# Fewer, contiguous parameter loads with transposes on TensorE in the setup of a two-layer decoder trunk

## The diff under test

The loads of gm_ln_b, gm_ln_g and glu_b go into rows of one tile PA, those of lam_re, lam_im (twice, side by side) and ssm_d into rows of one tile LT, each row contiguous in DRAM. log_step is broadcast whole to 128 partitions. c_re and c_im are loaded as 128 rows of 64, twice side by side, four loads each in place of 16. All of them write the layer's key. `setup_layer` transposes PA, LT and the C tiles on TensorE in float32 and copies the columns from PSUM to where they were loaded before; the halving of lng and glub is done in those copies. The bfloat16 cast and transposes of C go away. Each layer has 23 loads on its key, where it had 53 (lng and glub had keys of their own).

```diff
@@ loads, for each layer l @@
-            P.dma(... out=lnb_col, in_=gm_ln_b[l].rearrange("h d -> d h") ...), writes=[SK], q=QS[qi[0] % 2])
-            P.dma(... out=lng[l][:], in_=gm_ln_g[l].rearrange("h d -> d h") ...), writes=["lng%d" % l])
-            P.dma(... out=glub[l][:], in_=glu_b[l].rearrange("(c p) -> p c", p=128) ...), writes=["glub%d" % l])
+            qdma(lambda e, l=l, a=I_["PA"]: e.dma_start(out=a[0:4, :], in_=dr["gm_ln_b"][l]), SK)
+            qdma(lambda e, l=l, a=I_["PA"]: e.dma_start(out=a[4:8, :], in_=dr["gm_ln_g"][l]), SK)
+            qdma(lambda e, l=l, a=I_["PA"]: e.dma_start(out=a[8:10, :], in_=dr["glu_b"][l].rearrange("(c p) -> c p", p=128)), SK)
+            for o in range(2):
+                qdma(lambda e, l=l, o=o, a=I_["LT"]: e.dma_start(out=a[0:16, o * 64:(o + 1) * 64], in_=dr["ssm_lam_re"][l]), SK)
+                qdma(lambda e, l=l, o=o, a=I_["LT"]: e.dma_start(out=a[16:32, o * 64:(o + 1) * 64], in_=dr["ssm_lam_im"][l]), SK)
+            qdma(lambda e, l=l, a=I_["LT"]: e.dma_start(out=a[32:48, :].rearrange("g (s c) -> g s c", s=8),
+                                                      in_=dr["ssm_d"][l].rearrange("(g o c) -> g o c", o=1, c=16).to_broadcast([16, 8, 16])), SK)
+            qdma(lambda e, l=l, a=I_["L16"]: e.dma_start(out=a, in_=dr["ssm_log_step"][l].rearrange("(o g) -> o g", o=1).to_broadcast([128, 16])), SK)
             for gl in range(2):
-                P.dma(... lre[rs_, :] <- ssm_lam_re[l] "(gp gl) p -> gl p gp" ...)
-                P.dma(... lim[rs_, :] <- ssm_lam_im[l] "(gp gl) p -> gl p gp" ...)
-                P.dma(... lst[rs_, :] <- ssm_log_step[l] "(o gp gl) -> gl o gp", to_broadcast([64, 8]) ...)
...
-                for nm, key in (("ssm_c_re", "Ctr"), ("ssm_c_im", "Cti")):
-                    for gp in range(8):
-                        P.dma(... out=a[gp * 16:(gp + 1) * 16, gl * 64:(gl + 1) * 64], in_=dr[nm][l, 2 * gp + gl, :, :]), ...)
-            for s in range(8):
-                P.dma(... out=dcol[s * 16:(s + 1) * 16, :], in_=ssm_d[l].rearrange("(g c) -> c g", c=16) ...)
+            for nm, key in (("ssm_c_re", "CTr"), ("ssm_c_im", "CTi")):
+                for t in range(2):
+                    for o in range(2):
+                        qdma(lambda e, l=l, t=t, o=o, nm=nm, a=I_[key]: e.dma_start(
+                            out=a[:, t * 128 + o * 64: t * 128 + (o + 1) * 64], in_=dr[nm][l].rearrange("(t gi) c p -> t (gi c) p", t=2)[t]), SK)
@@ setup_layer(l) @@
+            pf, pfk = nf()
+            P.op("pe", ... e.transpose(pf[:, 0:10], I_["PA"][0:10, :], identf[0:10, 0:10]), reads=RK + ["identf"], writes=[pfk])
+            P.op("dve", ... e.tensor_copy(out=lnb_col, in_=pf[:, 0:4]), reads=[pfk], writes=[K])
+            P.op("dve", ... e.tensor_scalar_mul(out=lng[l][:], in0=pf[:, 4:8], scalar1=0.5), reads=[pfk], writes=["lng%d" % l])
+            P.op("dve", ... e.tensor_scalar_mul(out=glub[l][:], in0=pf[:, 8:10], scalar1=0.5), reads=[pfk], writes=["glub%d" % l])
+            pf2, pfk2 = nf()
+            P.op("pe", ... e.transpose(pf2[:, 0:48], I_["LT"][0:48, :], identf[0:48, 0:48]), reads=RK + ["identf"], writes=[pfk2])
+            for gl in range(2):
+                P.op("dve", ... e.tensor_copy(out=lre[rs_, :], in_=pf2[rs_, gl:16:2]), reads=[pfk2], writes=[K])
+                P.op("dve", ... e.tensor_copy(out=lim[rs_, :], in_=pf2[rs_, 16 + gl:32:2]), reads=[pfk2], writes=[K])
+                P.op("dve", ... e.tensor_copy(out=lst[rs_, :], in_=I_["L16"][rs_, gl:16:2]), reads=RK, writes=[K])
+            P.op("dve", ... e.tensor_copy(out=dcol, in_=pf2[:, 32:48]), reads=[pfk2], writes=[K])
...
-            for key, dst in (("Ctr", Cre), ("Cti", Cim)):
-                P.op("dve", ... e.tensor_copy(out=Ctb, in_=src), reads=RK, writes=[K])
-                P.op("pe", ... e.transpose(pb[:, 0:128], Ctb, identb[:]), reads=[K, "identb"], writes=[pbk])
-                P.op("dve", ... e.tensor_copy(out=dst, in_=pb[:, 0:128]), reads=[pbk], writes=[K])
+            for key, dst in (("CTr", Cre), ("CTi", Cim)):
+                for t in range(2):
+                    P.op("pe", ... e.transpose(pfc[:, 0:128], I_[key][:, t * 128:(t + 1) * 128], identf[:]), reads=RK + ["identf"], writes=[pfck])
+                    for gl in range(2):
+                        P.op("dve", ... e.tensor_copy(out=dst[rs_, :] (groups 4t to 4t+3), in_=pfc[rs_, 0:128] (groups of parity gl)), reads=[pfck], writes=[K])
```

More of the change, by code:

```diff
@@ L386, in build_program, with qdma @@
         qi = [0]
+        def qdma(fn, SK):
+            P.dma(fn, writes=[SK], q=QS[qi[0] % 2])
+            qi[0] += 1
         for l in range(DEPTH):
@@ L389, in build_program @@
             SK = "sin%d" % l
-            I_["wraw"] = tmp32(512); I_["bs_bc"] = tmp32(512); I_["lnb_col"] = tmp32(4)
-            I_["lre"] = tmp32(8); I_["lim"] = tmp32(8); I_["lst"] = tmp32(8)
-            I_["Bre"] = tmp32(128); I_["Bim"] = tmp32(128); I_["Ctr"] = tmp32(128); I_["Cti"] = tmp32(128); I_["dcol"] = tmp32(16)
+            I_["wraw"] = tmp32(512); I_["bs_bc"] = tmp32(512)
+            I_["PA"] = tmp32(128); I_["LT"] = tmp32(128); I_["L16"] = tmp32(16)
+            I_["Bre"] = tmp32(128); I_["Bim"] = tmp32(128); I_["CTr"] = tmp32(256); I_["CTi"] = tmp32(256)
@@ L393, in build_program @@
             INP.append(I_)
[L394 to L398, removed]
@@ L399, in build_program @@
-            qi[0] += 1
-            P.dma(lambda e, l=l: e.dma_start(out=lng[l][:], in_=dr["gm_ln_g"][l].rearrange("h d -> d h"), allow_slow_non_contiguous=True), writes=["lng%d" % l])
-            P.dma(lambda e, l=l: e.dma_start(out=gluw[l][:], in_=dr["glu_w"][l].rearrange("(k p) n -> p k n", p=128)), writes=["gluw%d" % l], q="pool")
-            P.dma(lambda e, l=l: e.dma_start(out=glub[l][:], in_=dr["glu_b"][l].rearrange("(c p) -> p c", p=128), allow_slow_non_contiguous=True), writes=["glub%d" % l])
+            qdma(lambda e, l=l, a=I_["wraw"]: e.dma_start(out=a.rearrange("p (h s) -> p h s", h=4), in_=dr["gm_w_s"][l].rearrange("h t s -> t h s")), SK)
@@ new lines, in build_program @@
+            qdma(lambda e, l=l, a=I_["bs_bc"]: e.dma_start(out=a, in_=dr["gm_b_s"][l].rearrange("(o h) d -> o (h d)", o=1).to_broadcast([128, 512])), SK)
+            qdma(lambda e, l=l, a=I_["PA"]: e.dma_start(out=a[0:4, :], in_=dr["gm_ln_b"][l]), SK)
+            qdma(lambda e, l=l, a=I_["PA"]: e.dma_start(out=a[4:8, :], in_=dr["gm_ln_g"][l]), SK)
+            qdma(lambda e, l=l, a=I_["PA"]: e.dma_start(out=a[8:10, :], in_=dr["glu_b"][l].rearrange("(c p) -> c p", p=128)), SK)
+            P.dma(lambda e, l=l: e.dma_start(out=gluw[l][:], in_=dr["glu_w"][l].rearrange("(k p) n -> p k n", p=128)), writes=["gluw%d" % l], q="pool")
@@ L403, in build_program @@
+            qdma(lambda e, l=l, a=I_["L16"]: e.dma_start(out=a, in_=dr["ssm_log_step"][l].rearrange("(o g) -> o g", o=1).to_broadcast([128, 16])), SK)
             for gl in range(2):
                 rs_ = slice(gl * 64, (gl + 1) * 64)
-                P.dma(lambda e, l=l, gl=gl, rs_=rs_, a=I_["lre"]: e.dma_start(out=a[rs_, :], in_=dr["ssm_lam_re"][l].rearrange("(gp gl) p -> gl p gp", gl=2)[gl],
-                                                                        allow_slow_non_contiguous=True), writes=[SK], q=QS[qi[0] % 2])
@@ L407, in build_program @@
[L407 to L418, removed]
@@ L419, in build_program @@
-                qi[0] += 1
-                for nm, key in (("ssm_c_re", "Ctr"), ("ssm_c_im", "Cti")):
-                    for gp in range(8):
-                        P.dma(lambda e, l=l, gl=gl, gp=gp, nm=nm, a=I_[key]: e.dma_start(out=a[gp * 16:(gp + 1) * 16, gl * 64:(gl + 1) * 64], in_=dr[nm][l, 2 * gp + gl, :, :]),
-                              writes=[SK], q=QS[qi[0] % 2])
-                        qi[0] += 1
-            for s in range(8):
-                P.dma(lambda e, l=l, s=s, a=I_["dcol"]: e.dma_start(out=a[s * 16:(s + 1) * 16, :], in_=dr["ssm_d"][l].rearrange("(g c) -> c g", c=16),
-                                                            allow_slow_non_contiguous=True), writes=[SK], q=QS[qi[0] % 2])
-                qi[0] += 1
+                qdma(lambda e, l=l, gl=gl, rs_=rs_, a=I_["Bre"]: e.dma_start(out=a[rs_, :].rearrange("p (g c) -> p g c", g=8),
+                                                                       in_=dr["ssm_b_re"][l].rearrange("(gp gl) p c -> gl p gp c", gl=2)[gl]), SK)
@@ new lines, in build_program @@
+                qdma(lambda e, l=l, gl=gl, rs_=rs_, a=I_["Bim"]: e.dma_start(out=a[rs_, :].rearrange("p (g c) -> p g c", g=8),
+                                                                       in_=dr["ssm_b_im"][l].rearrange("(gp gl) p c -> gl p gp c", gl=2)[gl]), SK)
+            for nm, key in (("ssm_c_re", "CTr"), ("ssm_c_im", "CTi")):
[3 more added lines that the diff above has]
+                            out=a[:, t * 128 + o * 64: t * 128 + (o + 1) * 64], in_=dr[nm][l].rearrange("(t gi) c p -> t (gi c) p", t=2)[t]), SK)
```

(31 more changed lines are left out.)

## What the kernel has to compute

```python
for layer in range(2):
    z = x @ w_in[layer]                      # (16, 2048, 1024) @ (1024, 2560)
    u_a, v_a, g_a, x_b, g_b, q_x, g_x = split(z)
    # A: LayerNorm of v per head (gm_ln_g, gm_ln_b), causal mix in chunks of 128
    y_a = gelu(u_a) * (tril(gm_w_s) @ LN(gelu(v_a)) + gm_b_s)
    # B: 16 groups x 64 complex states, 16 channels a group
    step    = exp(log_step)                  # (16,)
    lam_bar = exp((lam_re + 1j*lam_im) * step)           # (16, 64)
    b_bar   = ((lam_bar - 1) / lam) * (b_re + 1j*b_im)   # (16, 64, 16)
    h_t     = lam_bar * h_{t-1} + b_bar @ x_b[t]
    y       = gelu(real((c_re + 1j*c_im) @ h) + d * x_b)
    y_b     = y * sigmoid(y @ glu_w + glu_b)
    # X: cross-attention into 256 memory tokens
    y_x = attention(q_x, mem @ w_k, mem @ w_v)
    out = concat(y_a*silu(g_a), y_b*silu(g_b), y_x*silu(g_x)) @ w_out
    x = LN(alpha * x + out) * ln_g + ln_b
```

## Baseline

| What | Value |
|---|---|
| time, median of 2 runs | 2884.78 us (2880.72 to 2888.83) |
| the profiled execution: its own time | 2878.16 us |
| the profiled execution: span of its slowest core | 2876.6 us |
| spans of the 8 cores | 2864.2 to 2876.6 us |
| busy: TensorE / VectorE / ScalarE / GpSimd | 1585.7 / 1229.0 / 791.8 / 269.3 us |
| chain that ended last: TensorE / VectorE / ScalarE / DMA / issue | 34 / 24 / 14 / 11 / 11% of the span |

### Its profile

How to read it: one execution, slowest core, us unless ns; L and a number is a source line. 1 busy time by engine, 2 the same in 40 slices (tenths; PEclk the granted TensorE clock), 3 DMA queues, 4 the chain that set the end, 5 groups by cost and what they waited for, 6 DMA issues and landing times.

```text
span 2876.6 us, 31380 instructions; the slowest of 8 cores (2864.2 to 2876.6 us)
## 1 busy us (share of the span) xinstructions
PE 1585.7 (55%) x10510; PEld 908.3 (32%) x10510; DVE 1229.0 (43%) x2491; ACT 791.8 (28%) x1111; POOL 269.3 (9%) x276
## 2 busy tenths in 40 slices
PE   0000111767575757575767585856575757575764
PEld 0000000434243434343434253433343434343431
DVE  0000660335244445454545435453636363636364
ACT  0000000342424232323232333333232324232322
POOL 2000000001100020102000201010101010101000
PEclk9999855777677777777777776777777777777777
DMA  9000106113410362234103613251225142412000
GB/s 112 4 10 2 44 15 183 15 18 50 73 23 23 59 118 45 59 52 67 27 18 59 124 25 95 30 81 15 44 30 122 26 103 30 70 19 45 1 30 30
DMA packets 183151, 143.36 MB, mean 50 GB/s; under 512 B 122960, under 2 KB 158032, under 8 KB 180432
## 3 DMA queue, kind: packets, MB, share of 16 engines
q0 software_dynamic: 144032, 65.94, 19.7%
q1 hardware_dynamic: 29280, 74.60, 7.7%
q10 hardware_dynamic: 9680, 0.81, 0.3%
HBM read 184.17 MB, written 23.08 MB: 72 GB/s over the span
## 4 chain that ended last, share of the span: by engine, by line
PE 34%; DVE 24%; ACT 14%; DMA 11%; issue 11%; POOL 3%; DVEq 1%; ACTq 0%; POOLq 0%; SPq 0%
PE psf L835 8%; PE psf L925 5%; PE psf L739 4%; PE psf L901 3%; PE psf L761 3%; ACT arP L642 3%; PE psf L769 3%; ACT arX L647 3%; DVE stc L930 2%; PE psf L816 2%; DVE st L743 2%; PE psf L822 2%; DMA x_tok<-ssm_c_im 2%; DMA x_tok<-ssm_c_re 2%; DVE x_bf L866 2%
## 5 line engine op out<-in xcount | busy, mean ns | idle before, releaser
L769 PE MATMUL psf<-arX,win 128*128 128x512 bf16 x1024 | 261.4, 405 | 51.9 <-ACT arU L642 28.6
L835 PE MATMUL psf<-xbT,zu 128*128 128x64 bf16 x2048 | 240.4, 295 | 77.3 <-ACT xbT L647 77.3
L761 PE MATMUL psf<-arX,win 128*128 128x512 bf16 x1024 | 268.5, 412 | 9.4 <-DVE acc_t L927 9.4
L835 PEld LDWEIGHTS psf<-xbT,zu 128*128 128x128 bf16 x2048 | 236.3, 125 | 84.7 <-issue 84.7
L925 PE MATMUL psf<-wout,yT 128*128 128x512 bf16 x1024 | 246.3, 405 | 4.2 <-DVE yT L827 4.2
L743 DVE BATCH_NORM_STATS2 st<-arX 128x6 f32<-128x128 bf16 x256 | 75.3, 294 | 287.0 <-ACT arX L642 265.5
L825 DVE RECIPROCAL arR<-psf 128x512 f32<-128x512 f32 x32 | 107.4, 3357 | 191.3 <-PE psf L822 116.2
L769 PEld LDWEIGHTS psf<-arX,win 128*128 128x128 bf16 x1024 | 102.9, 103 | 199.4 <-issue 96.5
L446 PE MATMUL psb<-identb,x_bf 128*128 128x128 bf16 x8 | 1.2, 302 | 285.7 <-DVE x_bf L441 285.7
L739 PE MATMUL psf<-win,arX 128*128 128x512 bf16 x512 | 148.4, 461 | 16.0 <-ACT arX L647 16.0
L925 PEld LDWEIGHTS psf<-wout,yT 128*128 128x128 bf16 x1024 | 106.1, 104 | 138.6 <-issue 34.5
(11 more groups left out here) (180 smaller groups left out, 2486.8 us busy)
## 6 DMA issues: line engine op xcount, KB each, us to landing
win<-w_in POOLq DMA_DIRECT2D x96, 256.0 KB, 5.5
wout<-w_out POOLq DMA_DIRECT2D x32, 512.0 KB, 6.2
x_tok<-x SPq DMA_DIRECT2D x32, 512.0 KB, 13.4
out<-x_tok SPq DMA_DIRECT2D x32, 512.0 KB, 2.9
win<-w_in POOLq DMA_DIRECT2D x8, 1024.0 KB, 11.6
win<-w_in POOLq DMA_DIRECT2D x16, 512.0 KB, 10.9
wsz<-sc_ws SPq DMA_DIRECT2D x8, 1024.0 KB, 8.3
ez<-sc_ez SPq DMA_DIRECT2D x8, 1024.0 KB, 7.1
```

Of the source, the lines that this page charges most:

```text
L761: P.op("pe", lambda e, pf=pf, kt=kt, col0=col0: e.matmul(pf[:, :], lhsT=win[:, kt, col0:col0 + 128], rhs=xT[:, kt, :], start=(kt == 0), st ...
L769: P.op("pe", lambda e, pf=pf, kt=kt, col0=col0: e.matmul(pf[:, :], lhsT=win[:, kt, col0:col0 + 128], rhs=xT[:, kt, :], start=(kt == 0), st ...
L835: P.op("pe", lambda e, pf=pf, gl=gl, s=s, c=c: e.matmul(pf[:, gl * J:(gl + 1) * J], lhsT=zu[:, gl, 112 - 16 * s:240 - 16 * s], rhs=xbT[:, ...
```

## Forecast, written ahead of the run

The prediction took a chain of small same-key loads, not bytes or an engine, as the bound before the setup: 122 us earlier less 10 given back is 112, so 2885 - 112 = 2773 us, range 2750 to 2797.

## Timing with the edit

Faster: a run takes 4.2% less time than it did.

The changed kernel took 2763.33 us (median of 11 runs, 2759.05 to 2784.10), the kernel before 2885.51 us (median of 10). The ratio is 0.9575, 95% interval 0.9547 to 0.9603: 122 us less. The profiled execution took 2764.04 us, its slowest core (core 5) 2762.5 us.

A forecast was written before the change was run, and what follows sets the result against it.

The forecast's parts named there:

- nothing but a chain of landings: Small loads before the setup: same-key loads each wait for the previous landing, 53 a layer, 1.5 to 8 us each.
- priced link by link: Layer 1's 23 remaining loads: 6 + 14 + 3 + 9 + 16 = 48 us, where the layer took 112.
- layer 0 ends near 101 us: Layer 0's small loads, begun under the weight loads, end near 101 us instead of 159.
- The first seven loads: Layer 0's first seven loads, under the weight loads, gain little and should again end near 68 us.
- the other sixteen: Layer 0's remaining sixteen loads after the first seven, claimed to cost about 33 us.
- the added copies and float32 transposes give back 10 us: In the setup: some twelve more VectorE copies and six float32 transposes per layer, about 5 us a layer, 10 in all.
- everything behind the setup moves forward whole: All work after the setup, the w_out load too, waits for it and keeps the whole gain.
- The way to the other side: Small loads: C loads and L16 broadcast some 5 us each, layer 0 throttled longer; about 50 us gain, 2835 us.
- 112 were forecast: Whole kernel: net gain of 122 - 10 = 112 us, from 2885 to 2773 us.
- the earlier start: Start of the setup, claimed at about 150 us, some 122 us earlier.

## Afterwards

### Why the prediction was right

The main cause of the 122 us: the small parameter loads stand in one chain, each waiting until the one before it has landed, nothing else runs meanwhile, and the change cuts the chain from 53 to 23 links a layer. The last load lands at 140.6 us instead of 271.4. With the waits between these loads taken away and not one load changed, the kernel before dropped from 2886.76 to 2724.01 us.

- That nothing but a chain of landings, each load waiting for the one before, bounds the stage of the small loads. Shown: in layer 1's stretch of 111.9 us the DMA engines were 7% busy and the compute engines idle, and removing the waits alone moved the first setup operation from 271.6 to 111.5 us. The Trainium skill ("DMA: Bandwidth & Descriptors", Anatomy of one DMA) gives a DMA a fixed part of about 2.0 us, mostly the confirmation that the last byte has landed; it states this for GpSimd's path. The traces agree that most of a small load's time does not depend on its size, on the SyncE and ScalarE queues with a smaller number: 1.53 us for 4 KB and 1.63 us for 32 KB. What fills that time, no run here shows.
- That the chain survives the change and is to be priced link by link: eight C loads of about 2 us, eight short loads into PA and LT at 1.8, log_step at an estimated 3, layer 1 in 48 us. Measured: 47.8 us; C 1.8 each with its gap, PA and LT 1.3 to 1.8, log_step 2.72. wraw and the bias took 3.96 and 4.77 us where 3.2 was put; the short loads and C, a little under their prices, made up for it.
- That layer 0 ends near 101 us. It ended at 92.8: here lies the size that was off. The first seven loads were put at 68 us, on the ground that the weight loads slow whatever runs beside them, and they had landed by 63.6; the other sixteen were put at 33 us and took 29. So the start moved by 131 us on the slowest core, not by 122; the average over the eight cores is 126.
- That the added copies and float32 transposes give back 10 us. Measured: 9.9 (171.1 to 181.0 us). They are on the path because the setup is one dependent sequence: a transpose waits for the copies before it.
- That everything behind the setup moves forward whole. Nearly: from the first w_out load on, the slowest core took 2433.9 us before and 2440.9 after, 7 us more. From the setup's last ScalarE operation on, the eight cores spread over 2431.8 to 2440.4 us before and 2434.0 to 2441.9 after, on average 2 us more, so most of the 7 us is a difference between cores.
- The way to the other side, wide C loads and a 128-fold broadcast of log_step at 5 us each, did not come: 128 rows of 256 bytes landed in 1.6 to 1.9 us, the broadcast in 2.72.

The sum in the end: 131 us earlier, 10 given back, 7 more behind the setup make 114 us between the two profiled spans (2876.6 to 2762.5), and 122 between the medians, since the profiled execution of before, 2878.16 us, lay 7 us under its median of 2885.51 and that of after on its own. 112 were forecast: the earlier start was worth more than the forecast, and the 7 us behind the setup took most of that back.

Which part of the change did it: the C loads alone, 32 made into 8 a layer with 256-byte rows in both forms, brought the kernel to 2822.60 us (63 us less); everything but the C loads brought it to 2832.64 (51 less). In layer 1's chain, which became 64.1 us shorter, fewer links (C, ssm_d, one of two log_step loads) account for about 59 us and shorter ones (log_step, lam) for about 10; other loads took 4.6 back. So shorter links are the smaller part. Where no load waits for another, the changed kernel was still about 30 us faster than the kernel before, 2691.75 against 2720.93 us, with 46 loads for 106 and 9,608 packets on the two queues of small loads for 21,680; which of the two counts matters there was not separated.

### What to carry to other kernels

Where loads wait for one another through a shared key, count the links and price each with a landing from the trace; bytes and DMA share do not give its length (here the DMA engines were 7% busy). Before loads are merged, ask whether they have to wait at all: here, dropping the waits between loads that write different places brought 161 us without touching a load, and merging them brought 122. The Trainium skill ("DMA: Bandwidth & Descriptors", Rules for kernel authors) advises both, to coalesce small transfers and to issue early, compute, and wait late so that the fixed cost overlaps. The runs agree, though here the loads overlapped one another and not compute; both together gave the lowest time, 2691.75 us, with the landings no longer one behind the other.

### What the runs showed of the hardware

In the chain of waits of the kernel before, two loads of the same shape, 64 partitions of 8 four-byte elements, lie a few links apart:

```profile
168.28 2.61 DMA x_tok<-ssm_lam_re
...
173.85 8.45 DMA x_tok<-ssm_log_step
```

lam_re fetches 512 different elements; log_step fetches 8 elements 64 times over, and took three times as long. In the kernel with the C loads alone changed it was 6.53 against 2.40 us. The broadcast of 16 contiguous elements to 128 partitions took 2.72 us in the changed kernel. That the repeated address is the reason was not isolated.
